# Attention output rows in the order 0, 1, 8, 9, ..., operands straight from x, and sixteen squares summed by TensorE

**Profiler page.** One profiled execution on the slowest core, in us unless ns is written; L12 is line 12 of the kernel. 1 busy time (PEld: TensorE's weight loads), 2 busy tenths in 40 slices (PEclk: granted clock), 3 DMA queues, 4 the chain that ended last, 5 costly groups with the idle time before them and its releaser, 6 DMA issues. The chain is left out here.

```text
span 2425.9 us, 44616 instructions
## 1 busy us (share of the span) xinstructions
PE 2362.9 (97%) x18773; PEld 2339.9 (96%) x18773; DVE 1481.9 (61%) x1855; ACT 936.2 (39%) x1491; POOL 335.6 (14%) x335
## 2 busy tenths in 40 slices
PE   9999999999999995999999999999999999999997
PEld 8999999999999985899999999999999999999997
DVE  6823645546522567888888888888888522332226
ACT  6422222223322344555555555555555411221114
POOL 0010101010111012222212222222212000000004
PEclk9999999999999998999999999999999999999998
DMA  7332434232622222433333333333333632422222
GB/s 287 105 119 88 113 88 118 82 111 84 228 88 91 96 93 95 146 111 119 119 119 119 111 112 108 108 117 119 119 119 137 244 96 88 166 88 91 90 90 92
DMA packets 88673, 285.59 MB, mean 118 GB/s; under 512 B 15672, under 2 KB 20104, under 8 KB 86432
## 3 DMA queue, kind: packets, MB, share of 16 engines
q1 hardware_dynamic: 82224, 248.12, 31.8%
q0 software_dynamic: 6112, 34.62, 4.0%
q10 hardware_dynamic: 144, 0.05, 0.0%
HBM read 257.23 MB, written 25.52 MB: 117 GB/s over the span
## 5 line engine op out<-in xcount | busy, mean ns | idle before, releaser
L1721 PE MATMUL ps_out<-parts,w_hi 128*128 128x272 f32 x2448 | 464.5, 290 | 12.7 <-ACT w_hi L1148 9.7
L1774 PE MATMUL ps_out<-d_part,w_hi 128*128 128x272 f32 x2560 | 426.3, 289 | 6.7 <-DVE x_t L2489 3.2
L1377 PE MATMUL ps_out<-a_hi,w_hi 128*128 128x272 f32 x1952 | 406.8, 290 | 0.9 <-DVE w_lo L1830 0.9
L1377 PE MATMUL ps_out<-a_lo,w_hi 128*128 128x272 f32 x1952 | 404.0, 288 | 0.0
L1377 PE MATMUL ps_out<-a_hi,w_lo 128*128 128x272 f32 x1952 | 403.9, 289 | 0.0
L1721 PEld LDWEIGHTS ps_out<-parts,w_hi 128*128 128x128 f32 x2448 | 384.7, 189 | 13.8 <-ACT w_hi L1148 9.9
L1774 PEld LDWEIGHTS ps_out<-d_part,w_hi 128*128 128x128 f32 x2560 | 361.3, 189 | 7.4 <-issue 3.9
L1721 PE MATMUL ps_out<-parts,w_lo 128*128 128x272 f32 x1224 | 354.2, 289 | 0.0
L1721 PE MATMUL ps_a<-parts,w_hi 128*128 128x272 f32 x1680 | 319.7, 290 | 3.0 <-DVE w_lo L2287 3.0
L1377 PEld LDWEIGHTS ps_out<-a_hi,w_hi 128*128 128x128 f32 x1952 | 305.6, 188 | 5.0 <-issue 4.1
L1377 PEld LDWEIGHTS ps_out<-a_lo,w_hi 128*128 128x128 f32 x1952 | 305.7, 188 | 0.0
(11 more groups left out here) (428 smaller groups left out, 3472.5 us busy)
## 6 DMA issues: line engine op xcount, KB each, us to landing
w_raw<-in_wall SPq DMA_DIRECT2D x322, 512.0 KB, 4.2
raw_far<-in_wall SPq DMA_DIRECT2D x84, 512.0 KB, 4.5
hidden<-cv SPq DMA_DIRECT2D x43, 256.0 KB, 4.3
d_in<-hidden SPq DMA_DIRECT2D x10, 1088.0 KB, 11.2
x_t<-in_x SPq DMA_DIRECT2D x4, 1088.0 KB, 9.2
x_t<-in_x POOLq DMA_DIRECT2D x4, 1088.0 KB, 10.4
x_mid<-x_t POOLq DMA_DIRECT2D x2, 2176.0 KB, 6.9
x_t<-x_mid POOLq DMA_DIRECT2D x4, 1088.0 KB, 9.9
```

The costliest lines, as they stand in the source:

```text
L1377: ins_ = nc.tensor.matmul(out_bank(o, k)[:, 0:n[1]][:, ::-1], w, a[:, c, m:m + n[1]][:, ::-1], start=first and t == 0, stop=last and t == 2)
L1721: mm = nc.tensor.matmul(out[:, ::-1], w, t[:, a, k, :][:, ::-1], start=fresh and k == 0 and j == 0, stop=k == KH - 1 and j == 2, skip_grou ...
L1774: mm = nc.tensor.matmul(down_view(j)[:, k, :][:, ::-1], w, half(h[:, a, :], k)[:, ::-1], start=d == units[0] and b == 0 and t == 0, stop=d ...
```

**Old kernel.**

| | before |
|---|---|
| device time, median of 3 | 2425.19 us |
| the profiled execution's own time | 2427.44 us |
| its span | 2425.9 us |
| TensorE matmul busy | 2362.9 us (97%) |
| VectorE busy | 1481.9 us (61%) |
| ScalarE busy | 936.2 us (39%) |
| GpSimd busy | 335.6 us (14%) |
| granted TensorE clock, whole span | 0.99 |
| first attention output matmul starts | 880.86 us |
| first product of FFN column 0 (P_B11) starts | 956.83 us |
| first product of FFN column 1 starts | 996.80 us |
| granted clock, 942 to 953 us and 953 to 957 us | 0.68 and 0.59 |

**Computes.**

```python
x = x + mix                                              # four token mixers and w_out
x = x + cross_attend(rms_norm(x, norm_cross), mk, mv, w_q, w_o)
ffn, ffn_st = conv_ffn(rms_norm(x, norm_ffn), w_up, w_fconv, w_down, ffn_prefix)
x = x + ffn

def cross_attend(hn, k, v, w_q, w_o):
    ...
    return o.reshape(nb, t, MEM_WIDTH) @ w_o             # 512 -> 2048

def conv_ffn(hn, w_up, w_fconv, w_down, prefix):
    up = hn @ w_up                                       # 2048 -> 2 * 5504
    ...
```

**Change tried.** The attention output rows are computed in the order of the tiles 0, 1, 8, 9, 2, 3, 10, 11 and so on; the weight loads follow. The products' operands are made from x and the gain directly, not from a ScalarE copy of x times gain, and the low halves of a row are made after the next row's addition. ScalarE writes its squares to three slots (two buffers and the place of the norm's factor), and TensorE adds each square into its bank by two matmuls with ones, two rows later; GpSimd adds none in this norm and saves x in four transfers, not two. VectorE adds into x before it splits a weight unit; in column 0 the first weight sum stands ahead of the first weight split, and in column 1 the first split ahead of two sums.

```diff
@@ -75,6 +75,8 @@
 R_A11, R_A21, R_A22, R_A12 = range(4)
+O_UNITS = [0, 4, 1, 5, 2, 6, 3, 7]
+O_TILE = [2 * u + n for u in O_UNITS for n in range(2)]
@@ -326,7 +328,8 @@
         t1s = split_x.take("t1s", [P, KH, TH])
-        nb = split_x.take("nb", [P, 4, TH])
+        nb = split_x.take("nb", [P, 2, 2, TH])
+        vneg = split_x.take("vneg", [P, KD])
...
@@ -504,6 +506,10 @@
+        def square_slot(e):
+
+            return (sq_tmp[:, 0, :], sq_tmp[:, 1, :], rstd[:, :])[e % 3]
+
         def halves(ap):
@@ -616,14 +622,14 @@
                     sp.dma_start(x_t[:, 4 * m:4 * m + 4, :], x_d[:, 4 * m:4 * m + 4, :]).then_inc(x_in[m], 16)
-            with sp.Fori(3, U_FFN // RING) as i:
+            with sp.Fori(3, U_O // RING) as i:
                 for j in range(RING):
...
                     sp.dma_start(w_raw[:, j, :], wall[i * RING + j]).then_inc(landed[j], 16)
-            for n in range(U_FFN // RING * RING, U_FFN):
+            for n in range(U_O // RING * RING, U_FFN):
                 sp.wait_ge(lo_ready, n - RING + 1)
-                sp.dma_start(w_raw[:, n % RING, :], wall[n]).then_inc(landed[n % RING], 16)
+                sp.dma_start(w_raw[:, n % RING, :], wall[n if n < U_O else U_O + O_UNITS[n - U_O]]).then_inc(landed[n % RING], 16)
@@ -647,7 +653,7 @@
                 quarter(0, r)
-            sp.wait_ge(x_kept[1], 16)
+            sp.wait_ge(x_kept[1], 32)
             sp.wait_ge(late_lo, 2 + KH)
@@ -836,17 +842,16 @@
             pool.wait_ge(ssq, S_FFN)
-            for k in range(KD):
-                c = S_FFN * KD + k
-                pool.wait_ge(sq_done, c + 1)
-                if k == 0:
-                    nc.gpsimd.tensor_copy(sq_sum[:, :], sq_tmp[:, c % 2, :]).then_inc(sq_added, 1)
-                else:
-                    pool.wait_ge(sq_added, c)
-                    nc.gpsimd.tensor_tensor(sq_sum[:, :], sq_sum[:, :], sq_tmp[:, c % 2, :], ALU.add).then_inc(sq_added, 1)
-                if k == KH:
-                    pool.dma_start(x_mid[:, 0:KH, :], x_t[:, 0:KH, :]).then_inc(x_kept[0], 16)
-            pool.dma_start(x_mid[:, KH:KD, :], x_t[:, KH:KD, :]).then_inc(x_kept[1], 16)
+            def keep_x(n):
+                pool.dma_start(x_mid[:, n:n + 4, :], x_t[:, n:n + 4, :]).then_inc(x_kept[n // KH], 16)
+
+            at = S_FFN * KD
+            pool.wait_ge(sq_done, at + O_TILE.index(6) + 1)
+            keep_x(0)
+            keep_x(KH)
+            pool.wait_ge(sq_done, at + KD)
+            keep_x(KH + 4)
+            keep_x(4)
             pool.wait_ge(late_lo, 2)
@@ -1147,28 +1152,27 @@
-            for m in range(KD):
-                if m % 2 == 0:
-                    splits(Index(U_O + m // 2), 1)
+            for e in range(KD):
+                if e % 2 == 0:
+                    splits(Index(U_O + e // 2), 1)
+                m = O_TILE[e]
                 k = m % KH
+                act.wait_ge(evacuated, O_O + e + 1)
                 if m < KH:
-                    square_x(O_O, S_FFN, Index(m))
                     copy_hi(parts[:, 4, 0, k, :], x_t[:, m, 0:TH], gain(m)).then_inc(early_hi, 1)
...
                 else:
-                    act.wait_ge(evacuated, O_O + m + 1)
-                    act.wait_ge(mid_lo, k)
-                    act.wait_ge(mid_in, 2 * k)
-                    copy_hi(nb[:, 2:4, :].rearrange("p a t -> p (a t)"), x_t[:, m, :], gain(m)).then_inc(b2_in, 1)
-                    square_x(O_O, S_FFN, Index(m))
+                    copy_hi(parts[:, 2, 0, k, :], x_t[:, m, 0:TH], gain(m)).then_inc(mid_hi, 1)
                     act.wait_ge(mid_in, 2 * k + 1)
-                    copy_hi(parts[:, 0:3, 0, k, :], nb[:, 0:3, :]).then_inc(mid_hi, 1)
-                if m == 12:
+                    copy_hi(parts[:, 0:2, 0, k, :], nb[:, k % 2, :, :]).then_inc(mid_hi, 1)
+                act.wait_ge(sq_added, S_FFN * KD + max(0, e - 2))
+                nc.scalar.activation(square_slot(e), x_t[:, m, :], ACT.Square).then_inc(sq_done, 1)
+                if e == 12:
                     part_split(0)
-                if m == 15:
+                if e == 15:
                     part_split(1)
@@ -1257,7 +1261,7 @@
             snap_1(0)
-            act.wait_ge(x_kept[0], 16)
+            act.wait_ge(x_kept[0], 32)
             for k in range(KH):
@@ -1658,6 +1662,15 @@
+            def ones_square(e):
+
+                pe.wait_ge(sq_done, S_FFN * KD + e + 1)
+                for k in range(2):
+                    mm = nc.tensor.matmul(ps_b[:, k, 0:TH], ones(), half(square_slot(e), k), start=e == 0, stop=e == KD - 1)
+                    if e == KD - 1 and k == 0:
+                        mm.then_inc(sq_added, 1)
+                mm.then_inc(sq_added if e < KD - 1 else ssq, 1)
+
             def project(m, k):
@@ -1686,6 +1699,7 @@
                        o_hi, o_lo, (2, TH))
+                ones_square(m - 2)
@@ -1696,8 +1710,8 @@
                 elif i in (P_NT2, P_B21, P_T3):
-                    pe.wait_ge(mid_hi, k + 1)
-                    pe.wait_ge(mid_lo, k + 1)
+                    pe.wait_ge(mid_hi, 2 * k + 2)
+                    pe.wait_ge(mid_lo, 2 * k + 2)
                 elif i == P_B22:
@@ -1732,7 +1746,8 @@
                 if q == 0:
-                    sum_squares(S_FFN)
+                    ones_square(KD - 2)
+                    ones_square(KD - 1)
                 pe.wait_ge(snap, 4 * q + 1)
@@ -2324,16 +2339,16 @@
             dve.wait_ge(stored, 32)
-            for m in range(KD):
-                if m % 2 == 0:
-                    splits(Index(U_O + m // 2), 1)
-
-                dve.wait_ge(half_used, 2 * U_O + m + 1)
-                add_to_x(Index(O_O + m), m)
-                dve.wait_ge(evacuated, O_O + m + 1)
+            link(ts(vneg[:, :], vec[:, V_FFN:V_FFN + KD], -1.0, None, ALU.mult))
+
+            def minus(m):
+                return vneg[:, m:m + 1]
+
+            def x_low(e):
+
+                m = O_TILE[e]
                 k = m % KH
                 if m < KH:
-                    tt(t1s[:, k, :], x_t[:, m, 0:TH], x_t[:, m, TH:T], ALU.add).then_inc(t_sum, 1)
                     dve.wait_ge(early_hi, 3 * k + 1)
@@ -2341,21 +2356,41 @@
                 else:
-                    dve.wait_ge(b2_in, k + 1)
-                    link(tt(nb[:, 0, :], nb[:, 3, :], t1s[:, k, :], ALU.subtract))
-                    stt(nb[:, 1, :], x_t[:, k, TH:T], gain(k), nb[:, 3, :], ALU.mult, ALU.subtract).then_inc(mid_in, 1)
-                    stt(t1s[:, k, :], nb[:, 0, :], -1.0, nb[:, 2, :], ALU.mult, ALU.subtract).then_inc(mid_in, 1)
-                    dve.wait_ge(mid_hi, k + 1)
-                    tt(parts[:, 0:3, 1, k, :], nb[:, 0:3, :], parts[:, 0:3, 0, k, :], ALU.subtract).then_inc(mid_lo, 1)
-                if m == 12:
+                    dve.wait_ge(mid_hi, 2 * k + 1)
+                    stt(parts[:, 2, 1, k, :], x_t[:, m, 0:TH], gain(m), parts[:, 2, 0, k, :], ALU.mult,
+                        ALU.subtract).then_inc(mid_lo, 1)
+                    dve.wait_ge(mid_hi, 2 * k + 2)
+                    tt(parts[:, 0:2, 1, k, :], nb[:, k % 2, :, :], parts[:, 0:2, 0, k, :], ALU.subtract).then_inc(mid_lo, 1)
+
+            for e in range(KD):
+                m = O_TILE[e]
+                k = m % KH
+                dve.wait_ge(half_used, 2 * U_O + e + 1)
+                add_to_x(Index(O_O + e), m)
+                if e % 2 == 0:
+                    splits(Index(U_O + e // 2), 1)
+                dve.wait_ge(evacuated, O_O + e + 1)
+                if m < KH:
+                    tt(t1s[:, k, :], x_t[:, m, 0:TH], x_t[:, m, TH:T], ALU.add).then_inc(t_sum, 1)
+                else:
+                    dve.wait_ge(early_hi, 3 * k + 3)
+                    link(stt(nb[:, k % 2, 0, :], x_t[:, m, TH:T], gain(m), t1s[:, k, :], ALU.mult, ALU.subtract))
+                    stt(nb[:, k % 2, 1, :], x_t[:, k, 0:TH], minus(k), nb[:, k % 2, 0, :], ALU.mult,
+                        ALU.subtract).then_inc(mid_in, 1)
+                    stt(t1s[:, k, :], x_t[:, m, 0:TH], minus(m), nb[:, k % 2, 0, :], ALU.mult,
+                        ALU.subtract).then_inc(mid_in, 1)
+                if e:
+                    x_low(e - 1)
+                if e == 12:
+                    add_1(0)
                     part_split(0)
-                    add_1(0)
-                if m == 13:
+                if e == 13:
                     add_3(0)
-                if m == 14:
+                if e == 14:
                     add_2(0)
-                if m == 15:
+                if e == 15:
                     part_split(1)
+            x_low(KD - 1)
@@ -2421,9 +2456,9 @@
             join_22(0)
+            part_split(7)
             add_1(1)
             add_3(1)
-            part_split(7)
             add_2(1)
```

More of the change, by code:

```diff
@@ L451, in build @@
         early_lo = sem("early_lo")
-        b2_in = sem("b2_in")
         mid_in = sem("mid_in")
```

**Outcome.** The edit saved 1.0% of the run time.

The kernel after takes 2403.41 us (median of 4 runs, 2402.93 to 2404.03); the kernel before, beside it on the same chip, 2427.01 us (2425.16 to 2431.55). The ratio is 0.9895, with a 95% interval of 0.9883 to 0.9907: about 1% faster. The profiled execution has a span of 2402.2 us against 2425.9.

What follows compares the result with a forecast made beforehand. TensorE was taken as the limit in the output rows, 3.9 us a row against VectorE's 3; 69 + 14.5 + 5.5 = 89 us against 115.9, 27 us less, gave 2399 us, range 2391 to 2411.

Steps and rivals of the forecast that it cites:

- Where the time was to be gained: From the first attention output row to the second FFN column's first product: 115.9 us, of which 69 us are TensorE's matmuls.
- The sum: The stretch after the change: 69 us of matmuls, 14.5 of squares and 5.5 of waits, 89 us against 115.9.
- GpSimd's adds stretch VectorE's operations: In the output rows, a 272-column operation took 1.71 us while GpSimd added a square, its neighbour 0.43 us.
- About 3 us of VectorE per row: VectorE's estimated time for an output row after the change, against about 5.7 us in rows 9 to 16 before.
- The sixteen squares as a price of 14.5 us: Sums of squares on TensorE cost about 0.9 us each, 14.5 us for sixteen, making a row 3.9 us.
- The alternation of cheap and dear rows: In the output rows, one of the changes behind the estimate of about 3 us of VectorE per row; no own size.
- The removal of a hop over ScalarE: In the output rows, dropping the hop over a ScalarE copy helps bring VectorE to about 3 us; no own size.
- the delay of the low halves: In the output rows, deferring low halves by one row helps bring VectorE to about 3 us; no own size.
- The weights split earlier: Weights are split earlier; before, TensorE waited 9.7 us for the first late product's weights. No own size for the gain.
- The second column's first split ahead of two additions: At the second FFN column, where TensorE waited 3.0 us, the first split no longer stands behind two additions.
- 5.5 us of remaining waits: Waits left in the stretch: around the two late products, the first snapshot and the square root, 5.5 us.
- The way to a slower end: Squares in TensorE's queue wait for ScalarE, 2 us more per row; x's later save delays an operand: about 2430 us; slower 0.05.

**Why the prediction was right.**

**The main cause.** Before, VectorE set the pace of the sixteen output rows and of the first late product (the first product whose weights are split behind the rows): from its first to its last addition of a row into x it took 77.2 us, of which only 47.4 us are its own work at undisturbed length. 13.1 us were operations stretched while GpSimd added squares, and 16.2 us were waits for ScalarE's copies. The change takes away nearly all of both: the chain is 55.6 us, with 47.1 us of work, 1.8 us of waits for ScalarE and 6.0 us of waits for TensorE, and TensorE's wait before the first late product falls from 9.7 to 1.6 us. With the sum of squares moved to TensorE alone the kernel took 2415.7 us (chain 68.7 us), with the new rows and operands alone 2407.2 us (59.2 us), both measured beside a before of 2429.2 us; with all of the change it took 2403.4 us, beside a before of 2427.0. The two gains overlap because with both TensorE becomes the limit: it is busy for all of the 55.6 us. What the squares' move adds to the new rows is the smaller part: the two ratios, 0.9911 (0.9895 to 0.9928) and 0.9895 (0.9883 to 0.9907), overlap, and it is the stretch in the profile, 94.9 against 89.0 us, that shows it.

**Where the time was to be gained** (one stretch, 115.9 us from the first output row to the second FFN column's first product, 89 us after): it takes 89.0 us. The wait that the prediction put first, TensorE's 17.5 us for VectorE's additions into x, is gone. The prediction had VectorE as the limit in rows 9 to 16 alone; it was the limit in all sixteen, since it waited for no matmul between its first and its last addition (rows 1 to 8 took 4.1 us each). For the same reason the matmuls at half speed that the prediction named (granted clock 0.68 and 0.59 between 942 and 957 us, 1.00 after the change) cost nothing in the rows. The sum was right in part by luck: it had 83.5 us of TensorE's work and 5.5 us of waits; the waits were 4.1 us, so that 84.9 us were left for the work.

**GpSimd's adds stretch VectorE's operations** (1.71 us for one of 272 columns, 0.43 for its neighbour): right. With GpSimd out and nothing else changed, VectorE's 76 operations of the chain took 47.4 us instead of 60.5. In the kernel before, each of GpSimd's fourteen adds in the chain had one such operation, and it ended 0.3 us after the add did. The Trainium skill, page "SBUF — State Buffer", section "Who interferes with whom", states that a VectorE instruction with two SBUF inputs contends with a GpSimd instruction that reads SBUF, and that the later one blocks until the first is through. By that rule an operation that starts with the add should end right behind it; the trace agrees (0.3 us). Which of the two came first it does not settle: in most rows from the ninth on the stretched operation's record starts 0.04 to 0.05 us ahead of the add's. Where VectorE was clearly ahead, by 0.68 us in a row of the kernel with the new rows alone, the add itself took 1.75 us instead of 1.35.

**About 3 us of VectorE per row**: too low as a pace. Its work is 47.1 us for fifteen rows, 3.1 us each; but with fourteen of the squares taken off TensorE, so that VectorE set the pace, the chain took 52.1 us, 3.5 us a row, with waits for ScalarE's weight splits of 1.2 to 1.4 us in every fourth row.

**The sixteen squares as a price of 14.5 us**: right as TensorE's work, wrong as what leaving them out would save. Each does cost TensorE 0.9 us (a row with its square takes 3.92 us, one without 3.0), but the kernel without fourteen of them took 2402.0 us, the same as 2403.4 within the intervals. VectorE at 3.5 us a row fills the time that they leave, the wait before the first late product grows from 1.6 to 5.3 us, and the matmuls behind it start slower (0.79 us for a pair instead of 0.49, at a granted clock of 0.50). The sum held because TensorE's 3.9 us a row are still above VectorE's; they are so by 0.4 us and not by the 0.9 us that the prediction had.

**The alternation of cheap and dear rows** was listed among the reliefs; in the order 0 to 15 the kernel took 2402.5 us, so the time shows no gain from it. In the profile that order's stretch is 3.7 us longer, which is made up for behind it, in part in the down projection; whether the alternation is worth some 2 us stays open. The removal of a hop over ScalarE and the delay of the low halves were listed beside it: put back one at a time, with the squares on GpSimd, they cost 1.4 us (not separated from the spread) and 3.6 us (3.3 us in VectorE's chain). How the rest of the new rows' gain divides among them, their sum, and the addition ahead of the split stays open.

**The weights split earlier**: a small part. The first late product started 7.0 us behind the last addition before, 5.8 us with the squares alone, which keeps the old order, and 5.3 us after; about 0.5 us is left for the order, which was not tried by itself.

**The second column's first split ahead of two additions**: not shown to be a gain. The 3.0 us wait went, but one of 1.6 us came at the next product. In the run with the squares alone, which keeps the old order, neither wait occurs: there VectorE took up the second column's third and fourth weight block 13.6 us after the start of the third product (P_NT2), against 16.9 us before and 17.3 us after. With the new order and the rows from 0 to 15 neither occurs either. So both orders were seen with a wait and without one; it seems that the arrival of these loads decides and the order only chooses where the wait falls, but the order by itself was not tried.

**5.5 us of remaining waits**: 4.1 us in the stretch, and 1.6 us just behind it.

**Why 2403.4 and not 2399 us.** The stretch gave its 27 us, but the profiled span fell by 23.7. Some 2.6 us of the difference lie between the last column's product and the last part of the down projection, which the change does not touch: 489.4 us before, 492.0 after. In the one profile of each kernel this part took 488.9 to 492.1 us, with no relation to the edit that I can see, so I do not count it as a cost of the change; what sets it stays open.

**The way to a slower end**, TensorE held up by squares that are not ready: it did not occur. No wait of TensorE for a square shows in the rows, where each square is used two rows after its output row.

**What to carry to other kernels.**

When an engine sets the pace, split its chain into work, stretched work and waits before counting operations: here the work stayed at 47 us, and 21.6 us came from the other two. An accumulation can be moved to a busier engine when that engine is waiting in this very stretch; what it costs is then decided by the next limit, and not by its own duration. After such a change two engines can be nearly level, and a further relief of one alone, here of TensorE by fourteen squares, gives next to nothing.

**What the runs showed of the hardware that was not expected.**

Which VectorE operation is stretched depends on what meets GpSimd's add: in the old rows it was a scalar_tensor_tensor each time (mostly 1.3 to 1.7 us), in the new rows a tensor_tensor of 272 columns took 1.58 us instead of 0.43. With the new rows GpSimd's adds cost VectorE 6.9 us (53.9 - 47.1) instead of 13.1, fourteen adds within the chain in either. So the price of an add on GpSimd depends on VectorE's order of work. The rows show how it met them less; this is one add in the kernel with the new rows alone:

```profile
899.74 1.34 POOL L855 TENSOR_TENSOR sq_sum<-sq_sum,sq_tmp 128x544 f32<-128x544 f32 x1 [2.16 <-ACT sq_tmp L1178]
899.80 0.72 DVE L1884 TENSOR_TENSOR x_t<-ps_out,x_t 128x544 f32<-128x544 f32 x1
900.64 1.52 DVE L1849 TENSOR_TENSOR w_lo<-w_raw,w_hi 128x1024 fp32r<-128x1024 f32 x1
```

The addition into x, one of whose inputs is in PSUM, runs beside the add at its usual 0.72 us, and the split that starts 0.9 us into the add grows only from 1.22 to 1.52 us. No run tried to place the adds so on purpose.
